# Blocks, attention and output of a decoder step as one program, with attention's first steps between the last block slots

## The diff under test

The stage end goes. Blocks and attention become one block of the program. Attention takes over semaphores of earlier stages: SyncE clears them one by one in the blocks' rounds 6 to 11 (and, for the output, after attention's second turn), and other engines wait for `cleared_ok` or `again_ok` before they use them. Attention's first steps (`Prologue`) move into slots 48 to 53 of the block loop, where only the tail of block 15 is left. The loads of the sample's memory keys and the first two key pairs are issued once all but two products are done; a pair's keys and latents have semaphores of their own. The sample's first steps use other PSUM banks. The diff leaves out changes of indentation alone; unmarked lines stand with their old indentation.

```diff
+class Again:
+
+
+    def __init__(self, handles):
+        self.handles = list(handles)
+        self.used = []
+
+    def sem(self, name):
+        self.used.append(self.handles.pop(0))
+        return self.used[-1]
+
+    def all(self, names):
+        return [self.sem(n) for n in names.split()]
+
+    def clear(self, eng, part=0, parts=1):
+        for handle in self.used[part::parts]:
+            eng.sem_clear(handle)
...
+            if 6 <= s < 12:
+                over.clear(sp, s - 6, 6)
+            if s == 12:
+                sp.nop().then_inc(keep.cleared_ok, 1)
+        sp.wait_ge(pr_ok, SLOTS - 2)
         for j in range(2):
             sp.wait_ge(lat_out[j], 32 * (MINIS - 1))
             sp.wait_ge(lat_t_out[j], 16 * (MINIS - 1))
-        late.load_sample(sp, t)
-        late.load_pair(sp, t, 0)
-        late.load_pair(sp, t, 1)
+        sp.dma_start(late.mk_s, t["mem_k_s"]).then_inc(late.mk_s_in, 16)
+        late.load_keys(sp, t, 0)
+        late.load_keys(sp, t, 1)
+        sp.dma_start(late.masks, t["c_masks"]).then_inc(late.mask_in, 16)
+        sp.wait_ge(pr_ok, SLOTS - 1)
+        sp.dma_start(late.state_s, t["state_s"]).then_inc(late.state_in, 16)
+        late.load_latents(sp, t, 0)
+        late.load_latents(sp, t, 1)
         late.load_pair(sp, t, 2)
+        sp.wait_ge(pr_ok, SLOTS)
         store(BLOCKS - 1)
         sp.wait_ge(state_ok, MINIS)
         sp.dma_start(t["ret_p"], state[MINIS % 2][:, :, :]).then_inc(keep.state_out, 16)
-        sp.wait_ge(lat_out[0], 32 * MINIS)
-        sp.wait_ge(lat_t_out[0], 16 * MINIS)
...
+            pro.pool(pool, n)
...
+            pro.pe(pe, n)
             sample(n)
...
+    def high(self, act, n):
+        late, g = self.late, self.g
+        for m in self.pairs_of(n):
+            of = slice(2 * m, 2 * m + 2)
+            act.wait_ge(late.pair_in[m], 16)
+            act.copy(late.keys_h[:, :, of, :], late.keys[:, 0:2, of, :])
+            act.copy(late.rope_keys_h[:, of, :], late.keys[:, 2, of, :]).then_inc(g.k_hi_ok, 1)
+        if n >= 2:
+            act.wait_ge(g.s_ps, BEFORE[n - 1])
+        for i in range(3):
+            last = act.copy(late.q_h[n % 2][:, i, :], self.queries(n, i))
+        last.then_inc(g.q_hi_ok, 1)
+
+    def low(self, pool, n):
+        late, g = self.late, self.g
+        for m in self.pairs_of(n):
+            of = slice(2 * m, 2 * m + 2)
+            pool.wait_ge(g.k_hi_ok, m + 1)
+            pool.tensor_tensor(late.keys_l[:, 0:2, of, :], late.keys[:, 0:2, of, :], late.keys_h[:, :, of, :], ALU.subtract)
+            pool.tensor_tensor(late.keys_l[:, 2, of, :], late.keys[:, 2, of, :], late.rope_keys_h[:, of, :], ALU.subtract).then_inc(g.k_lo_ok, 1)
+        pool.wait_ge(g.q_hi_ok, n + 1)
+        for i in range(3):
+            last = pool.tensor_tensor(late.q_l[n % 2][:, i, :], self.queries(n, i), late.q_h[n % 2][:, i, :], ALU.subtract)
+        last.then_inc(g.q_lo_ok, 1)
+
+    def product(self, pe, y):
+        n, c = SLOT[y]
+        m, w = ORDER[n], width(n, c)
+        late, g = self.late, self.g
+        if y >= SCORE_BANKS:
+            pe.wait_ge(g.ch_ok, y - SCORE_BANKS + 1)
+        pe.wait_ge(g.k_lo_ok, min(2 * c + 2, m + 1))
+        pe.wait_ge(g.q_lo_ok, n + 1)
+        of = slice(c * CHUNK, c * CHUNK + w)
+        for i in range(3):
+            high = late.keys_h[:, i, of, :] if i < 2 else late.rope_keys_h[:, of, :]
+            mm = split_product(pe, self.ps[:, y % SCORE_BANKS, 0:w * P], late.q_h[n % 2][:, i, :], late.q_l[n % 2][:, i, :],
+                               high.rearrange("p b q -> p (b q)"), late.keys_l[:, i, of, :].rearrange("p b q -> p (b q)"), i == 0, i == 2)
+        mm.then_inc(g.s_ps, 1)
...
+    def pe(self, pe, n):
+        keep, a, g = self.keep, self.a, self.g
+        if n == 49:
+            pe.wait_ge(keep.cleared_ok, 1)
+            pe.wait_ge(self.c_ok, BLOCKS)
+            pe.wait_ge(self.kv_acc_ok, STEPS)
+            pe.transpose(self.ps_low, keep.low[:, 0:1], keep.ident[:, :]).then_inc(g.low_ps, 1)
+            pe.wait_ge(self.k_ok, BLOCKS)
+            pe.wait_ge(self.v_ok, BLOCKS)
+            pe.wait_ge(self.late.mk_s_in, 16)
+            for h in range(HEADS):
+                mm = pe.matmul(self.ps_ms[:, h, :], keep.z_s[:, T_MQ + h:T_MQ + h + 1], self.late.mk_s[:, h, :], start=True, stop=True)
+            mm.then_inc(g.ms_ps, 1)
+        if n == 50:
+            pe.wait_ge(g.diag_ok, 1)
+            pe.wait_ge(self.exp_ok, STEPS)
+            for h in range(HEADS):
+                mm = pe.matmul(self.heads_v[:, h, :], keep.ones[:, :], a.diagonal[:, h, :], start=True, stop=True)
+            mm.then_inc(g.vb_ps, 1)
+        if n == 53:
+            pe.wait_ge(g.share_ok, 1)
+            pe.transpose(self.ps_share, a.share[:, :, :].rearrange("u j n -> u (j n)"), keep.ident[0:1, 0:1]).then_inc(g.share_ps, 1)
+
+    def dve(self, dve, n):
+        keep, a, g = self.keep, self.a, self.g
+        if n == 48:
+            dve.wait_ge(keep.cleared_ok, 1)
+            self.link = linker(dve, g.chain)
+            for h in range(HEADS):
+                dve.tensor_scalar(a.diagonal[:, h, :], keep.ident[:, :], keep.kv_s[:, S_RV + h:S_RV + h + 1], None, ALU.mult)
+            dve.tensor_scalar(a.key_s[:, :], keep.kv_s[:, S_RK:S_RK + HEADS], float(HD ** -0.5), None, ALU.mult).then_inc(g.diag_ok, 1)
+        if n == 49:
+            dve.wait_ge(g.low_ps, 1)
+            of = self.ps_low.rearrange("u (j n) -> u j n", j=QUADS)[:, :, 0:ROWS_Q].rearrange("u j (i h) -> u j i h", h=HEADS)
+            self.link(dve.tensor_reduce(a.least[:, :, :], of.rearrange("u j i h -> u h i j"), AX_X, ALU.min))
+            self.link(dve.tensor_reduce(a.lowest[:, :], a.least[:, :, :], AX_X, ALU.min))
+            dve.wait_ge(g.clear_ok, 1)
+            dve.tensor_tensor(a.share[:, :, 0:ROWS_Q].rearrange("u j (i h) -> u j i h", h=HEADS),
+                              a.lowest[:, :].unsqueeze(1).unsqueeze(1).to_broadcast([1, QUADS, QUADS, HEADS]), of, ALU.subtract).then_inc(g.below_ok, 1)
+        if n == 50:
+            dve.wait_ge(g.ms_ps, 1)
+            self.link(dve.tensor_reduce(a.top_s[:, :], self.ps_ms, AX_X, ALU.max))
+            dve.tensor_tensor(a.p_s[:, :, :], self.ps_ms, a.top_s[:, :].unsqueeze(2).to_broadcast([1, HEADS, NMEM]), ALU.subtract).then_inc(g.shift_ok, 1)
+        if n == 53:
+            dve.wait_ge(g.vb_ps, 1)
+            dve.wait_ge(g.fade_ok, 1)
+            dve.wait_ge(g.diag_ok, 1)
+            state_s = self.late.state_s
+            for h in range(HEADS):
+                last = dve.scalar_tensor_tensor(state_s[:, h, :], self.heads_v[:, h, :], a.key_s[:, h:h + 1], state_s[:, h, :], ALU.mult, ALU.add)
+            last.then_inc(g.new_ok, 1)
+
+    def act(self, act, n):
+        g, state_s = self.g, self.late.state_s
+        if n == 50:
+            act.wait_ge(self.keep.cleared_ok, 1)
+            act.wait_ge(g.below_ok, 1)
+            act.activation(self.a.share[:, :, 0:ROWS_Q], self.a.share[:, :, 0:ROWS_Q], ACT.Exp).then_inc(g.share_ok, 1)
+            self.high(act, 0)
+            act.wait_ge(self.late.state_in, 16)
+            for h in range(HEADS):
+                last = act.activation(state_s[:, h, :], state_s[:, h, :], ACT.Copy, scale=DECAY[h])
+            last.then_inc(g.fade_ok, 1)
+
+    def pool(self, pool, n):
+        if n == 48:
+            pool.wait_ge(self.keep.cleared_ok, 1)
+            pool.memset(self.a.share[:, :, :], 0.0).then_inc(self.g.clear_ok, 1)
+        if n == 51:
+            self.low(pool, 0)
...
+        sp.wait_ge(left.lat_out[0], 32 * MINIS)
+        sp.wait_ge(left.lat_t_out[0], 16 * MINIS)
+        sp.wait_ge(keep.state_out, 16)
             late.load_pair(sp, t, 7)
+        sp.wait_ge(pro.cat_ok, MINIS)
+        sp.wait_ge(pro.t_ok, BLOCKS)
+        sp.wait_ge(t_ps, 2)
+        over_blocks.clear(sp)
+        sp.nop().then_inc(keep.again_ok, 1)
             for i in range(W_FIRST):
...
-            high(0)
-            act.wait_ge(state_in, 16)
-            for h in range(HEADS):
-                last = act.activation(state_s[:, h, :], state_s[:, h, :], ACT.Copy, scale=DECAY[h])
-            last.then_inc(fade_ok, 1)
-            high(1)
             act.wait_ge(shift_ok, 1)
             act.activation(p_s[:, :, :], p_s[:, :, :], ACT.Exp, scale=MEM_SCALE).then_inc(exps_ok, 1)
-            act.wait_ge(below_ok, 1)
-            act.wait_ge(clear_ok, 1)
-            act.activation(share[:, :, 0:ROWS_Q], share[:, :, 0:ROWS_Q], ACT.Exp).then_inc(share_ok, 1)
+        pro.high(act, 1)
             exponential(0)
             copy_probs(0)
...
+        pe.wait_ge(shift_ok, 1)
             for y in FIRST[0:CHUNKS[0]]:
                 product(y)
-            pe.wait_ge(share_ok, 1)
-            pe.transpose(ps_share, share[:, :, :].rearrange("u j n -> u (j n)"), keep.ident[0:1, 0:1]).then_inc(share_ps, 1)
             pe.wait_ge(new_ok, 1)
             for h in range(HEADS):
```

(202 more changed lines are left out.)

849 lines of the change are left out of this document (396 added, 453 removed).

## The program it belongs to

```python
def project(h, pos, norm_g, w_in, qnorm_g, w_uq, w_uk, kvnorm_g):
    z = rms_norm(h, norm_g) @ w_in
    rq, rk, rv, cq, ckv, kpe, mq, gate = _split_cols(z, IN_SIZES)
    ...
    return rq, rk, rv, q_lat, q_pe, ckv, kpe, mq, gate

def mla_prompt(q_lat, q_pe, ckv, kpe):
    ...
        s = jnp.einsum('bqhc,bkc->bhqk', ql, ckv) + jnp.einsum('bqhr,bkr->bhqk', qp, kpe)
        ...
        p = jax.nn.softmax(s, axis=-1).astype(ckv.dtype)
        return jnp.einsum('bhqk,bkc->bqhc', p, ckv)

def mem_attend(q, mk, mv):
    s = jnp.einsum('bthd,bmhd->bhtm', q, mk).astype(jnp.float32) * MEM_SCALE
    p = jax.nn.softmax(s, axis=-1).astype(mv.dtype)
    return jnp.einsum('bhtm,bmhd->bthd', p, mv).reshape(B, T, MEM_W)

def merge(h, ret_o, mla_lat, mem_o, gate, ret_gn_g, w_uv, w_out):
    ret = head_norm(ret_o, ret_gn_g)
    mla = jnp.einsum('bthc,chd->bthd', mla_lat, w_uv).reshape(B, T, MLA_W)
    cat = jnp.concatenate([ret, mla, mem_o], axis=-1) * jax.nn.silu(gate)
    return h + cat @ w_out
```

## Baseline

| what | us |
|---|---|
| median of 3 runs | 643.52 (642.65 to 661.07) |
| profiled execution, its own time | 648.1 |
| its span, slowest core (core 1) | 646.3 |
| TensorE busy | 604.1 (93%) |
| TensorE busy in 466 to 476 us of the trace | 10.00 of 10, granted clock 1.00 |
| in 476 to 486 us | 3.08 of 10, granted clock 0.78 |
| in 486 to 496 us | 5.90 of 10, granted clock 0.71 |
| in 496 to 506 us | 8.22 of 10, granted clock 1.00 |
| last block's state product (L1340) and scores (L1371) | 1.06 and 1.08 |
| value broadcast of the sample (L2252) | 1.16 |

### Profiler output for the unedited kernel

One profiled execution on the slowest core, in us unless ns is written; L12 is line 12 of the kernel. 1 busy time (PEld: TensorE's weight loads), 2 busy tenths in 40 slices (PEclk: granted clock), 3 DMA queues, 4 the chain that ended last, 5 costly groups with the idle time before them and its releaser, 6 DMA issues. The chain is left out here.

```text
span 646.3 us, 12457 instructions; the slowest of 8 cores (631.2 to 646.3 us)
## 1 busy us (share of the span) xinstructions
PE 604.1 (93%) x5039; PEld 501.8 (78%) x5039; DVE 330.8 (51%) x679; ACT 223.2 (35%) x459; POOL 189.6 (29%) x233
## 2 busy tenths in 40 slices
PE   2999999999999999999999899999966899998995
PEld 2999999578887787878788778788853688877882
DVE  3656559835555246635454466435325323433595
ACT  5336464333312322332233123323114433426332
POOL 1038220233333324341443242413115342004101
PEclk9999999989999899999999999999997989999998
DMA  7889947663254255335454443250049940015201
GB/s 198 260 261 309 302 134 248 202 208 134 70 198 149 94 179 166 98 100 174 167 180 126 147 140 125 96 178 21 23 135 265 295 164 1 0 34 195 98 1 65
DMA packets 41346, 96.03 MB, mean 149 GB/s; under 512 B 6982, under 2 KB 23112, under 8 KB 38986
## 3 DMA queue, kind: packets, MB, share of 16 engines
q1 hardware_dynamic: 37706, 74.27, 36.9%
q0 software_dynamic: 3584, 20.97, 9.5%
HBM read 85.25 MB, written 9.98 MB: 147 GB/s over the span
## 5 line engine op out<-in xcount | busy, mean ns | idle before, releaser
L191 PE MATMUL first_ps<-kv_high,first_xh 128*128 128x512 f32 (+1 forms) x192 | 73.3, 382 | 0.0
L191 PE MATMUL first_ps<-kv_high,kv_xh 128*128 128x512 f32 (+1 forms) x192 | 73.1, 381 | 0.0
L192 PE MATMUL first_ps<-kv_low,kv_xh 128*128 128x512 f32 (+1 forms) x192 | 71.0, 370 | 0.0
L192 PE MATMUL first_ps<-kv_low,first_xh 128*128 128x512 f32 (+1 forms) x192 | 71.0, 370 | 0.0
L193 PE MATMUL first_ps<-kv_high,kv_xl 128*128 128x512 f32 (+1 forms) x192 | 70.9, 369 | 0.0
L193 PE MATMUL first_ps<-kv_high,first_xl 128*128 128x512 f32 (+1 forms) x192 | 70.8, 369 | 0.0
L191 PE MATMUL first_ps<-op_xh,op_wh 128*128 128x258 f32 x184 | 56.6, 308 | 12.2 <-DVE op_wl L428 11.6
L192 PE MATMUL first_ps<-op_xl,op_wh 128*128 128x258 f32 x184 | 53.1, 289 | 0.0
L193 PE MATMUL first_ps<-op_xh,op_wl 128*128 128x258 f32 x184 | 53.1, 289 | 0.0
L412 DVE TENSOR_TENSOR op_wl<-raw,op_wh 128x1024 fp32r<-128x1024 f32 x22 | 30.1, 1367 | 31.5 <-ACT op_wh L330 31.5
L191 PEld LDWEIGHTS first_ps<-op_xh,op_wh 128*128 128x128 f32 x184 | 35.9, 195 | 13.0 <-issue 11.6
(11 more groups left out here) (368 smaller groups left out, 1339.1 us busy)
## 6 DMA issues: line engine op xcount, KB each, us to landing
raw<-w_tiles SPq DMA_DIRECT2D x23, 512.0 KB, 6.8
first_rows<-x_rows SPq DMA_DIRECT2D x16, 512.0 KB
out_w<-w_out SPq DMA_DIRECT2D x12, 512.0 KB, 6.6
first_xr<-x_t SPq DMA_DIRECT2D x8, 512.0 KB, 4.8
kv_xr<-x_t SPq DMA_DIRECT2D x8, 512.0 KB, 4.9
late_keys<-s_keys SPq DMA_DIRECT2D x8, 384.0 KB, 8.0
kv_rot<-rot_all SPq DMA_DIRECT2D x16, 144.0 KB, 2.8
mid_w_mem_keys<-w_mem SPq DMA_DIRECT2D x4, 512.0 KB, 7.6
```

The lines of the kernel that those rows point to most:

```text
L191: pe.matmul(out, high_w, high_x, start=start, stop=False)
L192: pe.matmul(out, high_w, low_x, start=False, stop=False)
```

## Forecast, written ahead of the run

The prediction took the first scores' wait for the key split, behind TensorE's in-order work, to bound the boundary; 643.5 us less about 2.5 us gave 641.0 us, range 636.5 to 644.8.

## Measured

The edit cost 0.71% of the run time.

The changed kernel takes 648.62 us (median of 5 runs, 647.49 to 664.51). Against the kernel before it is 1.0071 times as long, with a 95% interval of 1.0054 to 1.0089: slower by 0.7%, about 4.6 us. In some executions of either kernel a whole die shows a lower clock and takes some 20 us more; the ratios leave those out.

A forecast was written before the change was run, and what follows sets the result against it.

The forecast's parts named there:

- The barrier's 9.13 us: At the boundary before attention: ScalarE stood 9.13 us, freed without the barrier only if nothing else holds the key split back.
- The new loads: On SyncE behind block 14's store: the sample's memory keys start only 2.3 us earlier and land 5.5 us later, near 478.
- The key split: ScalarE's split of keys into high and low parts: begins near 485.7, after copying the last latents' transposes (0.5 us).
- the transposes: Last latents' transposes on TensorE: near 484.5 instead of 478.9, behind logits 3.33 us, products about 2 and value broadcast about 1.2.
- about 487: GpSimd's root for the last outputs, made before its key split: slips from 481.38 to about 487.
- near 492.5: End of GpSimd's low parts, on which the first scores wait: 5.1 us after their first input.
- From there the order is as before: From the first scores on, attention keeps its order, and the loads start about 2 us earlier too.
- the first scores, forecast about 2 us earlier: First attention scores after the last block product: about 2 us earlier, not 9.
- hidden behind the key split: Before the change, memory logits (3.33 us) and share work lie hidden in the key split's 6.1 us.
- The way to slower that it named: Memory keys land late under key loads issued right behind them; TensorE stalls some 6 us more ahead of the tail.
- Its time of 647 us: Whole kernel's time if the memory keys land late under the key loads: 647 us.
- the semaphore clears: On SyncE beside the block products: off the path, with no time counted for them.

## Afterwards

### Why the prediction was wrong

The prediction was 641.0 us with a range of 636.5 to 644.8; measured were 648.6 us, and 0.7% more than before instead of 0.4% less. The chance of 0.93 for a change within 2% held, the direction didn't.

**The main cause.** Taking away the barrier let attention's opening steps into the tail of the blocks, and there they cost twice. First, TensorE works in order, and the sample's memory logits were put ahead of block 15's last products: on the slowest core TensorE stood 2.7 us for the memory keys' load and then took 3.0 us for the logits, while the tail that releases the key split waited. With the same four matmuls on data already on the core (rotated queries, so the sample's memory attention comes out wrong), and so without the wait, the kernel took 643.5 us instead of 648.6; with the logits put back behind the tail, 645.0. Second, those matmuls and the value broadcast had stood right ahead of the first scores, and TensorE's clock had risen to 1.00 while they ran, on all eight cores. Gone from there, they left it idle 5.2 us, and the first score product ran at a granted clock of 0.50: a matmul of 512 columns every 0.43 us instead of 0.23. With TensorE kept busy there by matmuls that nobody reads the kernel took 645.2 us, and with the wait away as well 641.4, 0.4% faster than before. That the logits alone held the clock is not shown: put back behind the tail without the broadcast, with 2.55 us of idle TensorE behind them, they left the first product at 3.1 to 3.6 us on every core from its first to its ninth start (1.9 before).

**What held.** The barrier's 9.13 us were not to be won, as the prediction said. The new loads stood behind the store of block 14 and the memory keys landed after 5.66 us (5.5 forecast). All marks here and below count from the end of the last block product, 474.9 us before and 471.6 after (the prediction had 474.6 for the first). The key split, whose start waits for the last latents' transposes, was forecast at +10.8 and began at +10.9. That this is so close is partly luck: the transposes were forecast to be done at +9.6 and were at +10.3, and the prediction had 1.2 us from there to the split with only 0.5 us of it named, where the trace has 0.6.

**The step that failed** is the one after it: "about 487" for the last outputs' root on GpSimd (+12.1), "near 492.5" for the low parts of keys and queries, on which the first scores wait (+17.6), and "From there the order is as before". The root came at +13.7: 0.7 us are the later transposes, and 1.0 us is VectorE, which now ran the logits' maximum and shift, 1.21 us each, ahead of the output statistics that the root needs; the prediction counted the new work on TensorE and not on VectorE. The low parts were done at +20.3: GpSimd took 6.1 us instead of 5.1, since two of its subtractions took 1.84 us beside a VectorE product that ran from 489.57 to 490.80, where they took 0.88 before. It is so on all eight cores of the changed kernel; on all eight before, and on all eight with the logits put back behind the tail, this product ran later and the subtractions took 0.86 to 0.88 us. Without the wait for the load four cores had it either way: 1.84 us where the product began 0.1 to 0.3 us ahead of the subtractions, 0.86 where it began 0.8 us or more after their start. The Trainium skill, page "SBUF — State Buffer", section "SBUF: two separate sides", says that VectorE, in an operation with two SBUF inputs, and GpSimd take a shared port pair in turns, each for a whole instruction. These rows agree with it.

So the first scores, forecast about 2 us earlier, came 0.5 us later on the slowest core (+20.5 against +19.9) and 0.6 us later in the mean. And the order was as before, but not the speed: the first product took 4.0 us instead of 2.2. The prediction had seen that the logits were hidden behind the key split before the change, and took hidden work for work that can move freely. The Trainium skill, page "TensorE: Matmul & The Clock Gate", Part 1, says that the clock is held down by default and that activity releases it, and its table of the two states has 1.2 and 2.4 GHz. The rows agree: 0.50 and 1.00, 0.43 and 0.23 us.

**The way to slower that it named**, memory keys that land some 6 us late, is not what happened: they landed as forecast. Its time of 647 us was near the measured one for another reason.

**The end.** The prediction said that the semaphore clears lie on SyncE beside the block products, off the path, and had no term for the end. From the last store to the end of a core's span it is 3.3 us before and 4.8 after (means). The clear of the blocks' semaphores on GpSimd, 0.76 us, stood at the barrier that went away; now it stands at the end, with a barrier of its own, ahead of the 0.16 us clear that was there before. With all semaphores cleared in one piece (0.88 us) it was 4.3.

**The sum.** Mean over the cores: 1.9 us more from the last product to the residual load, a load at a fixed turn of attention, and 1.5 us more at the end, 3.4 us. When both kernels were run again unaltered (ratio 1.0064), in the executions that this ratio counts the mean core became 3.2 us longer (637.2 to 640.5) and the slowest, which sets the time, 4.0 us (642.5 to 646.5). That the slowest loses more fits the spread of TensorE's wait: where it was long the residual load came up to 48.1 us after the last product, where it was short as early as 44.5. No run shows this link by itself.

### What to carry to other kernels

Work that fills an engine's idle time ahead of a stage may be paying for something: on TensorE the clock had risen while it ran. Before moving it, look at the granted clock of the stretch that follows, and price that stretch at half clock. And when a stage's first steps go into the tail of the one before, put nothing that waits for a load ahead of the tail in an in-order queue: follow each engine's queue, not only that of the engine that was idle, to the instruction that releases the next stage. And when a stage end goes, look where its semaphore clear goes: here it moved to the end of the program.

### What was not expected of the hardware

- The wait cost more than its length. Without it the first scores came 4.0 us earlier, though the wait was 2.2 us (means over the cores): the logits after it took 2.9 us, without it 1.89 us at a granted clock of 1.00, and on four cores the two subtractions of GpSimd took 1.0 us less.
- The clock does not always come back with the first matmuls. With the logits behind the tail, 3.57 us of them ran at 0.50 on core 0, and after another idle 2.55 us the scores still began at 0.50 there.
- In the profiled executions some cores show a further stretch at 0.50, some 45 to 52 us after the last block product, in the middle of attention. It is on two cores of eight before and on five after; on those cores it took 121.4 to 121.6 us from the residual load to the last store, on the others 119.8 to 120.0. In another profiled execution of the unaltered changed kernel only two cores were so long, so it isn't counted as an effect of the change; what starts it stays open.
